# The first token half of two weight pairs ahead of the second, and the last down products by quarters

### What is the reference?

```python
def rmsnorm(x, gain):
    xf = x.astype(jnp.float32)
    y = xf * lax.rsqrt(jnp.mean(xf * xf, axis=-1, keepdims=True) + EPS)
    return y.astype(x.dtype) * gain

def swiglu(h, w_gate, w_up, w_down):            # 1024 -> 2816 -> 1024
    return (jax.nn.silu(h @ w_gate) * (h @ w_up)) @ w_down

for l in range(DEPTH):                          # DEPTH = 2
    x = x + 0.5 * swiglu(rmsnorm(x, ffn1_norm[l]), ffn1_w_gate[l], ffn1_w_up[l], ffn1_w_down[l])
    x = x + token_mixing(rmsnorm(x, mix_norm[l]), ...)   # dilated window, latent and differential attention
    x = x + 0.5 * swiglu(rmsnorm(x, ffn2_norm[l]), ffn2_w_gate[l], ffn2_w_up[l], ffn2_w_down[l])
return rmsnorm(x, final_norm)
```

### What does the change do?

- Feed-forward 0, group 0: the first two weight pairs do all four of their units of half 0, then the four of half 1. Tiles 8 to 15 are transposed between the products of half 0, as `TILES` says, in three PSUM slots that go round; the fourth holds the sums. The norm of half 1 comes ahead of the fifth unit. The table's signs and the lambdas move to fit.
- Last feed-forward, group 1: half 1 of the down products goes as two quarters of 512 tokens, 24 parts for 16. Output tiles 0 to 11 are transposed between them, and four are left behind the last product.
- In the mixing, the second pair's residue result lies in one piece (`resP[1]`), written by one copy for each head in place of four.

```diff
-    t.resV = [[z(o, 512 * 4, F32) for o in (80, 82, 84, 86)], [z(o, 512 * 4, F32) for o in (38, 136, 62, 88)]]
-    t.resV0 = z(80, S * 4, F32)
+    t.resV = [[z(o, 512 * 4, F32) for o in (80, 82, 84, 86)], [z(o, 512 * 4, F32) for o in (64, 66, 68, 70)]]
+    t.resP = [z(o, S * 4, F32) for o in (80, 64)]
...
+def parts_of(f, g):
+    if g == 0:
+        return [(k // 2, k % 2, (0, 1), ("d", f, g, k // 2, k % 2)) for k in range(16)]
+    if f < 3:
+        return [(k % 8, k // 8, (0, 1), ("d", f, g, k % 8, k // 8)) for k in range(16)]
+    return [(k % 8, min(k // 8, 1), ((0, 1), (0,), (1,))[k // 8], ("d", f, g, k % 8, k // 8)) for k in range(24)]
+
+Y_AT = {**{9 + i: i for i in range(8)}, **{18 + i: 8 + i for i in range(4)}}
...
-def unit_order(first):
-
-    return [(0, 0), (1, 0), (0, 1), (1, 1)] if first else [(0, 0), (0, 1), (1, 0), (1, 1)]
+def units(f, g, nfc):
+    order = []
+    if f == 0 and g == 0:
+        order = [(p, j, th) for th in range(2) for p in range(2) for j in range(2)]
+    for p in range(2 if order else 0, nfc // 2):
+        order += [(p, j, th) for j, th in ([(0, 0), (1, 0), (0, 1), (1, 1)] if g == 0 and p == 0 else
+                                           [(0, 0), (0, 1), (1, 0), (1, 1)])]
+    return order
+
+TILES = (1, 1, 1, 1, 1, 2, 1, 0)
...
 TensorE, ffn:
+            for nu, (p, j, th) in enumerate(units(f, g, nfc)):
+                n_ = np0 + p
                 b = n_ % 2
                 w.wait_ge("wgu%d" % b, T.at("wgu%d" % b, n_))
-                    if m == 0 and first and (j, th) == (0, 1):
-                        transposes(8, 16)
+                begin = f == 0 and g == 0 and nu < 8
+                for g_, nm in ((0, "g"), (1, "u")):
+                    key = (nm, n_, j, th)
+                    s = slot(key, i % 3 if begin else None)
+                    i += 1
...
+                    if begin and th == 0:
+                        for _ in range(TILES[2 * nu + g_]):
+                            in_tile(tile, i % 3)
+                            i += 1
+                            if tile > 8:
+                                ss_first(tile - 1)
+                            tile += 1
+                        if (nu, nm) == (3, "g"):
+                            ss_first(15)
-            for k in range(16):
-                dc, th = (k % 8, k // 8) if g else (k // 2, k % 2)
+            for k, (dc, th, ns, key) in enumerate(parts_of(f, g)):
...
-                    for n in range(2):
+                    for n in ns:
...
-                elif g and k >= 9:
-                    out_tile(k - 9, slot(("y", k - 9), 2 + (k - 9) % 2))
+                elif g and k in Y_AT:
+                    out_tile(Y_AT[k], slot(("y", Y_AT[k]), 2 + Y_AT[k] % 2))
...
-    for tt in range(7, 16):
-        out_tile(tt, slot(("y", tt), (tt + 1) % 4))
+    for tt in range(12, 16):
+        out_tile(tt, slot(("y", tt), tt % 4))
 ScalarE, ffn (k counts the units):
                 e.activation(t.sg[k % 2], t.SL[s], AF.Silu).then_inc(*T.free(s, key))
+                if k < 4:
+                    n = TILES[2 * k] + TILES[2 * k + 1]
+                    load(tile, tile + n)
+                    tile += n
+                if k == 3:
+                    scale(0, 1)
 VectorE, ffn:
+                if k == 2:
                     w.wait_ge("tabst", T.at("tabst", 0))
+                if k == 4:
+                    norm(0, 1)
+                    lambdas()
+                if k == 8:
+                    lambdas_end()
...
+                cols = slice(ns[0] * 512, ns[-1] * 512 + 512)
+                xs = t.xT[:, dc, th * 1024:(th + 1) * 1024][:, cols]
...
-                e.scalar_tensor_tensor(xs, t.SL[s], 0.5, xs, ALU.mult, ALU.add).then_inc(*T.free(s, key))
+                e.scalar_tensor_tensor(xs, t.SL[s][:, cols], 0.5, xs, ALU.mult, ALU.add).then_inc(*T.free(s, key))
-                elif g and k >= 10:
-                    y_out(k - 10)
+                elif g and k - 1 in Y_AT:
+                    y_out(Y_AT[k - 1])
 VectorE, residues:
-            if p == 0:
-                ins = e.tensor_copy(t.resV0[nr, :].rearrange("p (i r) -> p i r", r=16)[:, :, 4 * s4:4 * s4 + 4], src)
-            else:
-                for qc in range(4):
-                    ins = e.tensor_copy(t.resV[1][qc][nr, :].rearrange("p (i r) -> p i r", r=16)[:, :, 4 * s4:4 * s4 + 4],
-                                        src[:, 32 * qc:32 * qc + 32, :])
+            ins = e.tensor_copy(t.resP[p][nr, :].rearrange("p (i r) -> p i r", r=16)[:, :, 4 * s4:4 * s4 + 4], src)
```

More of the change, by code:

```diff
@@ L735, in freed, with in_tile @@
         w.wait_ge("free%d" % s, T.at("free%d" % s, key))
+    def in_tile(tt, s):
+        s = slot(("x", tt), s)
+        w.wait_ge("xin%d" % (tt % 8), T.at("xin%d" % (tt % 8), tt))
+        for c in range(8):
+            ins = e.transpose(t.SL[s][:, c * 128:(c + 1) * 128], t.xin[tt % 8][:, c * 128:(c + 1) * 128], t.ident)
+        ins.then_inc(*T.up("full%d" % s, ("x", tt)))
     def transposes(lo, hi):
         for tt in range(lo, hi):
[L739 to L743, removed]
+            in_tile(tt, tt % 2)
             if tt > lo:
@@ L775, in out_tile @@
         for c in range(8):
-            freed(("d", 3, 1, c, tt // 8))
+            freed(("d", 3, 1, c, max(tt // 4 - 1, 0)))
             ins = e.transpose(t.SL[s][:, c * 128:(c + 1) * 128], t.xT[:, c, tt * 128:(tt + 1) * 128], t.ident)
@@ L784, in ffn @@
         for g, (f0, nfc) in enumerate(GROUPS):
-            for p in range(nfc // 2):
-                n_ = st["np"]
-                st["np"] += 1
+            np0, i, tile = st["np"], 0, 8
+            st["np"] += nfc // 2
+            for nu, (p, j, th) in enumerate(units(f, g, nfc)):
+                n_ = np0 + p
                 b = n_ % 2
                 w.wait_ge("wgu%d" % b, T.at("wgu%d" % b, n_))
-                first = g == 0 and p == 0
-                for j, th in unit_order(first):
-                    if m == 0 and first and (j, th) == (0, 1):
-                        transposes(8, 16)
[L794 to L798, removed]
-                            for n in range(2):
[L800 to L806, removed]
@@ L807, in ffn @@
-            for k in range(16):
-                dc, th = (k % 8, k // 8) if g else (k // 2, k % 2)
+                begin = f == 0 and g == 0 and nu < 8
[3 more added lines that the diff above has]
+                    i += 1
+                    for c in range(8):
+                        w.wait_ge("h", T.at("h", (m, th, c)))
+                        for n in range(2):
+                            tq = th * 2 + n
+                            ins = e.matmul(t.SL[s][:, n * 512:(n + 1) * 512],
+                                           t.wgu[b][:, g_, c, j * 128:(j + 1) * 128],
+                                           t.hT[:, c, tq * 512:(tq + 1) * 512], start=(c == 0), stop=(c == 7))
+                    ins.then_inc(*T.up("full%d" % s, key))
+                    if m and g == 0 and nu == 0 and nm == "g":
+                        ss(m, 1, 2)
+                    if begin and th == 0:
[7 more added lines that the diff above has]
+                            ss_first(15)
@@ L811, in ffn @@
                 wd = t.wd1[dc] if g else t.wd[b]
-                key = ("d", f, g, dc, th)
                 s = slot(key, k % 2) if g else slot(key)
@@ L1309, in ffn @@
         for g, (f0, nfc) in enumerate(GROUPS):
[L1310 to L1331, removed]
+            np0, tile = st["np"], 8
+            st["np"] += nfc // 2
+            for nu, (p, j, th) in enumerate(units(f, g, nfc)):
+                n_ = np0 + p
+                k = st["k"]
+                st["k"] += 1
+                T.slot[("use", k)] = ("u", n_, j, th)
+                if k >= 2:
+                    freed(T.slot[("use", k - 2)])
+                key = ("g", n_, j, th)
+                s, nm, v = full(key)
+                w.wait_ge(nm, v)
+                e.activation(t.sg[k % 2], t.SL[s], AF.Silu).then_inc(*T.free(s, key))
+                if k < 4:
[4 more added lines that the diff above has]
+                    scale(0, 1)
+                if k == 6:
+                    w.wait_ge("lam", T.at("lam", ("t2_", 1)))
+                    for l_ in range(DEPTH):
+                        for nm in ("t1_", "t2_"):
+                            e.activation(cs(t, nm + str(l_)), cs(t, nm + str(l_)), AF.Exp).then_inc(
+                                *T.up("lame", (nm, l_)))
         if f < 3:
@@ L1644, in ffn @@
         for g, (f0, nfc) in enumerate(GROUPS):
[L1645 to L1652, removed]
-                    w.wait_ge("tabst", T.at("tabst", 0))
[L1655 to L1676, removed]
+            np0 = st["np"]
+            st["np"] += nfc // 2
+            if g:
+                full(("d", f, 0, 7, 1))
+            for p, j, th in units(f, g, nfc):
+                n_ = np0 + p
+                k = st["k"]
+                st["k"] += 1
+                if k == 2:
```

(17 more changed lines are left out.)

### What does the profiler show before the change?

The page is one execution under the profiler, slowest core; times in us unless marked ns, Lnnn a source line. Parts: engine busy times, 40 slices in busy tenths (PEclk is TensorE's granted clock), DMA queues, the critical chain, the costliest instruction groups (busy, mean ns, idle before and its releaser), DMA issues.

```text
span 3437.0 us, 60622 instructions; the slowest of 8 cores (3425.5 to 3437.0 us)
## 1 busy us (share of the span) xinstructions
PE 3307.1 (96%) x24302; PEld 1642.9 (48%) x24624; DVE 1178.7 (34%) x1602; ACT 1559.9 (45%) x1712; POOL 266.7 (8%) x330
## 2 busy tenths in 40 slices
PE   5999999999999999999999999999998999999998
PEld 3444444656445444444444444456663444444444
DVE  3452537432342262121341212643216223512114
ACT  5110125999589941101121011489958997210112
POOL 0000012000100000001000001100001010000010
PEclk7999999999999999999999999999999999999999
DMA  6344546001342302343514324520122431042342
GB/s 145 53 72 51 79 48 114 2 2 24 69 122 63 57 1 27 37 48 39 54 15 49 34 39 51 103 23 2 20 42 73 115 69 18 13 51 24 45 52 99
DMA packets 289073, 175.69 MB, mean 51 GB/s; under 512 B 158432, under 2 KB 271584, under 8 KB 285408
## 3 DMA queue, kind: packets, MB, share of 16 engines
q0 software_dynamic: 238048, 108.15, 24.9%
q1 hardware_dynamic: 50752, 63.64, 6.1%
HBM read 223.47 MB, written 30.47 MB: 74 GB/s over the span
## 4 chain that ended last, share of the span: by engine, by line
PE 81%; ACT 10%; DVE 3%; issue 3%; DMA 1%; SPq 0%; ACTq 0%; another core or an unknown queue 0%; DVEq 0%; POOL 0%; POOLq 0%
PE ps L801 35%; PE ps L818 17%; ACT arena L1402 7%; PE ps L1149 7%; PE ps L838 3%; PE ps L1007 3%; PE ps L1200 3%; PE ps L1164 3%; PE ps L1221 2%; PE ps L1027 2%; DVE arena L1596 1%; PE ps L1054 1%; ACT arena L1443 1%; PE ps L1112 1%; DMA arena<-i_dist 1%
## 5 line engine op out<-in xcount | busy, mean ns | idle before, releaser
L801 PE MATMUL ps<-arena 128*128 128x512 bf16 x5517 | 1221.3, 381 | 18.4 <-DVE arena L1596 12.4
L801 PEld LDWEIGHTS ps<-arena 128*128 128x128 bf16 x5632 | 550.7, 98 | 686.8 <-issue 27.6
L1331 ACT ACTIVATE arena<-ps 128x1024 f32<-128x1024 f32 x176 | 180.1, 1023 | 1334.9 <-PE ps L801 1334.9
L818 PE MATMUL ps<-arena 128*128 128x512 bf16 x2760 | 607.3, 379 | 3.0
L1402 ACT ACTIVATE arena<-ps 128x1024 bf16<-128x1024 f32 x512 | 499.7, 1021 | 25.2 <-PE ps L1007 8.4
L1666 DVE TENSOR_TENSOR arena<-arena,ps 128x1024 bf16<-128x1024 f32 x176 | 214.6, 1221 | 840.4 <-PE ps L801 840.3
L1443 ACT ACTIVATE arena<-ps 128x1024 bf16<-128x1024 f32 x528 | 490.2, 1085 | 26.0 <-PE ps L1095 13.0
L818 PEld LDWEIGHTS ps<-arena 128*128 128x128 bf16 x2816 | 275.5, 98 | 330.9
L1149 PE MATMUL ps<-arena 128*128 128x512 f16 x1024 | 310.0, 385 | 6.6 <-DVE arena L1878 2.7
L1007 PE MATMUL ps<-arena 128*128 128x512 bf16 x971 | 292.5, 378 | 18.0 <-ACT arena L1402 8.7
L1680 DVE SCALAR_TENSOR_TENSOR arena<-ps,arena 128x1024 f32<-128x1024 f32 x128 | 156.7, 1224 | 369.9 <-PE ps L818 369.6
(11 more groups left out here) (157 smaller groups left out, 2297.7 us busy)
## 6 DMA issues: line engine op xcount, KB each, us to landing
arena<-ffn_w_gate POOLq DMA_DIRECT2D x44, 512.0 KB, 8.7
arena<-ffn_w_up POOLq DMA_DIRECT2D x44, 512.0 KB, 11.4
arena<-i_dist POOLq DMA_DIRECT2D x34, 512.0 KB, 5.1
arena<-ffn_w_down POOLq DMA_DIRECT2D x32, 384.0 KB, 7.1
i_x<-arena SPq DMA_DIRECT2D x12, 1024.0 KB, 14.0
arena<-i_x SPq DMA_DIRECT2D x12, 1024.0 KB, 16.2
arena<-ffn_w_down POOLq DMA_DIRECT2D x32, 320.0 KB, 13.4
i_dist<-arena SPq DMA_DIRECT2D x68, 128.0 KB, 1.8
```

The costliest lines, as they stand in the source:

```text
L801: ins = e.matmul(t.SL[s][:, n * 512:(n + 1) * 512], t.wgu[b][:, g_, c, j * 128:(j + 1) * 128], t.hT[:, c, tq * 512:(tq + 1) * 512], start= ...
L818: ins = e.matmul(t.SL[s][:, n * 512:(n + 1) * 512], wd[:, fcl, :], t.aT[:, fcl, th * 1024 + n * 512:th * 1024 + (n + 1) * 512], start=(fcl ...
L1331: e.activation(t.sg[k % 2], t.SL[s], AF.Silu).then_inc(*T.free(s, key))
```

### How fast was the old version?

| | before |
|---|---|
| time, median of 3 runs | 3438.97 us (3438.27 to 3441.89) |
| the profiled execution's own time | 3438.59 us |
| its span (slowest core) | 3437.0 us |
| spans of the 8 cores | 3425.5 to 3437.0 us |
| TensorE busy | 3307.1 us, 96% |
| ScalarE busy | 1559.9 us, 45% |
| VectorE busy | 1178.7 us, 34% |
| GpSimd busy | 266.7 us, 8% |
| mean granted TensorE clock | 0.985 |

### What was expected?

TensorE was taken to bound the kernel (96% busy), so gains come where it waits: 8 to 9 us at the start, 3.3 at the end, about 3 in the residue copies, summed to 15 us, so 3424 us, range 3419 to 3431.

### Faster or slower?

New time over old: 0.9957, so close to no change.

| | before | after |
|---|---|---|
| time, median of all runs compared | 3441.02 us | 3425.2 us |
| ratio of after to before, 95% interval | | 0.9957 (0.9949 to 0.9966) |
| spans of the 8 cores in the profile | 3425.5 to 3437.0 us | 3408.7 to 3421.9 us |
| their mean | 3431.9 us | 3415.2 us |

The account below looks back on a forecast made before the run.

Parts of the forecast that it names:

- 8 to 9 us at the start: First feed-forward's second token half: interleaving the input tiles with products cuts TensorE's loss, a gain of 8 to 9 us.
- 3.3 at the end: After the last down product: four output tiles left instead of nine, ending at 3433.7 for 3437.0, a gain of 3.3 us.
- 3 in the mixing: Second pair's residue copies: 0.42 us saved a step, three or four steps in each layer, about 3 us.
- 21 us lost before and 13 after: Start: of 36.7 us TensorE loses 21 before the change; 13 us of losses stay or come after it.
- about 12 us for the block's transposes and sums: Start: TensorE's work on the second half's eight input tiles, counted within the 36.7 us beside 3.5 us of product.
- The three losses it named: Start, after the change: about 4 us at tiles 13 to 15, 3 until the first chunk, 6 while chunks feed products.
- The forecast said nine: End, before the change: nine output tiles are transposed after the last down product, which ends at 3415.4 us.
- six more come ahead of the product's end: End: six more tiles at 0.87 us, 5.2 us together, put the last down product's end near 3420.7 us.
- Its terms: End: product ends near 3420.7; add and first tile 5 us, three tiles 1.53 us each, store 3.1 us, giving 3433.7.
- the 0.42 us that the copies save: Mixing, second pair: two copies of 0.69 us replace eight small ones taking 1.81 us, saving 0.42 us a step.
- The rival, a late third weight pair: Start: its load and paired input tiles hold TensorE 10 us, clock falls, end gains nothing: 3442 us; no separate chance given.

### Why was the prediction right?

The forecast was 3424 us, between 3419 and 3431, out of three gains: 8 to 9 us at the start, 3.3 at the end, 3 in the mixing. The kernel takes 3425.2 us, a ratio of 0.9957 (0.9949 to 0.9966) to the kernel before.

**The main cause.** ScalarE's 2.5 us for each of the input tiles 8 to 15 (copy, square, diagonal) now run under products of 3.45 us, where TensorE used to wait for them in one block of 22 us at a mean granted clock of 0.82. The new start alone gave a ratio of 0.9976 (0.9963 to 0.9988), 8.3 us of the whole 14.8, with the first down product 8.8 us earlier. The same order of products with the eight tiles in one block behind them gave 1.0002 (0.9989 to 1.0015), with the first down product at 246.1 us for 244.6 before and 235.8 with the tiles between. So it is the interleaving, not the order, that pays. The Trainium skill, "Perfetto Trace Analysis", Optimization Strategy, names this move: a kernel whose most contended engine changes over time can gain by interleaving its regimes. Here the trace agrees: in the block of tiles ScalarE was busy for 19.2 of 22.3 us and TensorE for 14.0; interleaved, TensorE was busy for all of 24.0 us and ScalarE for 15.2.

**The start's size, 8 to 9 us for 8.8 to 10.0.** The forecast counted 21 us lost before and 13 after. On core 0, from the product on the last norm chunk of half 0 to the one on the last chunk of half 1, TensorE spent 25.4 us beyond its work at the full clock before and 15.8 after. Of that 15.2 and 10.1 us are idle time, and 10.3 and 5.8 us are matmuls that took longer than at the full clock, by the granted clock some 7 and 3 us and the rest the ends of groups that stand alone. The forecast had counted about 12 us for the block's transposes and sums as work, which at the full clock take 8.7 us (eight tiles at 0.87, eight sums at 0.22), and it left out that products behind a wait can run slowly. Both sides of its sum were a few us short, and that the difference held is in part luck. The three losses it named were there: 4.4 us for tiles 13 to 15 (4 said), 2.7 us until the first chunk (3 said), and 5.4 us while one pair of matmuls came each 1.2 us (6 said). Two that it did not name came with them on core 0: 0.83 us of a late start and 1.7 us of one slow product.

**The end, 3.3 us for 3.8.** Ten output tiles stood behind the last down product, paced by VectorE at 1.53 us each; now four do. The forecast said nine, but counted rightly that six more come ahead of the product's end. Its terms add up to 3433.4 us and not to the 3433.7 it gives, so it had 3.6 us in them. The down stage grew from 212.4 to 217.7 us (5.2 us said, 5.2 measured) and the tail fell from 22.0 to 12.9 us. Alone it gave 0.9984 (0.9973 to 0.9995). With quarters but only eight tiles between the products, stage and tail together took 232.5 us, for 230.3 with twelve and 234.4 before: the last four tiles are worth 2.2 us by this, and of the other 1.9 us about 1.3 fall to the two tiles more than before that stand ahead of the last product's end, by the estimate 2 x (1.53 - 0.87), and the rest to the smaller last add (0.69 for 1.23 us).

**The mixing, 3 us for 2.7.** One copy in place of four cut VectorE's part of a step from 1.81 to 1.39 us, and the two stretches together, 42.8 us before, shortened by 2.7 us in the changed kernel and by 3.8 us where the copies alone were changed. With eight copies in place of four they grew by 2.2 us. Five kernels with four copies range from 41.4 to 42.8 us with 42.2 on average, and against that average the gains are 2.1 and 3.2 us. The gain is 0.33 us a step and not the 0.42 us that the copies save; ScalarE has 2.19 us of its own in a step of 2.23, so it is likely what now holds the step, though no run here took that work away. The ratio of the kernel with this part alone, 0.9999 (0.9986 to 1.0012), can't show so little, as it goes by the slowest core; the mean span of the eight cores over the same runs fell by 2.2 us (0.6 to 3.8).

**The rival, a late third weight pair.** It is requested four products later in the order than before, and the forecast gave it a way to hold TensorE for 10 us. In the changed kernel no wait on a weight load shows between 38 and 250 us on any core. With the new start alone one core of eight waited 0.20 us for it. Requested 13.8 us before its first product, the pair has little to spare: loads of this kind landed 5.8 and 8.3 us after their issue (medians on core 0), and the second is issued 0.9 us behind the first. The wait that did come up was another: on core 0 one product started 0.83 us late, since VectorE, before it writes the third chunk's activations over the rotary table, waits for the table's store, which landed 8.6 us after its issue. The other cores had no such wait of TensorE.

**The parts add up.** 0.9976 x 0.9984 x 0.9999 = 0.9959, for 0.9957 measured together; each factor is uncertain by 0.0011 to 0.0013, so the close agreement is partly luck. So is that of the marks, 10.0 + 3.8 + 2.7 = 16.5 us for 16.7 us of mean span, as the long stretch between them varies by several us from core to core. Finer is the mean span of the eight cores over all runs behind each ratio: the start alone takes 8.6 us off it (7.2 to 9.9), the end alone 4.5 us (3.4 to 5.5), the copies alone 2.2 us (0.6 to 3.8), together 15.3 us; the changed kernel's mean span over its runs is 14.5 us below that of the kernel before in the experiments. So no loss of more than a few us between the parts is hidden.

### What carries over to other kernels?

Where a block of small jobs runs at the pace of another engine (2.5 us a tile on ScalarE for 1.1 us on TensorE), put one job behind each long product instead; reordering the products without spreading the jobs gave nothing. Read the gain from the engine's idle time and from its clock together: here 5.1 us were idle time and 4.5 us matmuls that no longer took longer than at the full clock. And where three small parts change at once, compare the cores' traces at marks between the parts, and learn a mark's noise from kernels that leave its stretch alone: the time of the slowest core could not tell a part of 3 us from nothing.

### What did the runs show that I had not expected?

Short waits can cost more than their length. In the changed kernel TensorE ran the products between the tiles of half 0 at the full clock (3.62 us each), until the waits of 1.75 us and, one product and one tile later, 2.67 us. One of the two products behind these waits then took 5.30 us for 3.62 (16 matmuls) on six of eight cores: on cores 0 and 1 the one behind the first wait, on cores 4 to 7 the one behind the second, on cores 2 and 3 neither. The windows of core 5 around it, the granted clock in the last column but two (the second window lies inside the slow product, 83.41 us and 5.30 us long):

```profile
79.50:83.10 3.60, 0.95 (x9) 0.77 (x8) 0.00 (x0) 3.32 (x5) 0.00 (x0) 1.00 0.00 0
83.10:86.00 2.90, 2.88 (x10) 1.30 (x11) 0.00 (x0) 2.33 (x2) 0.00 (x0) 0.68 0.00 0
```

The clock is still 1.00 while the engine stands idle and falls inside the busy product that follows, so the same wait costs 1.7 us more on one core than on another. Why it does so on some cores and not on others, no run here shows. The Trainium skill, "TensorE: Matmul & The Clock Gate", Part 1, says that the array's clock has two states, 1.2 and 2.4 GHz, chosen by how busy the engine has been of late. The trace agrees on the two states: the norm's pairs of matmuls, with 0.18 us between them, take 1.01 us at a granted clock of 0.50, and 0.59 us where it is at 1.00. The spacing of the pairs does not say which state holds: one pair each 1.2 us, on core 0 those of half 0 took 1.01 us up to 40.81 us and 0.59 us from 42.00 us on, and on core 5 still 1.01 us at 47.29 us.
